# Six weight loads moved from behind the join of the engines to ahead of it, in a two-block transformer on one core

**Profile.** The page is one execution under the profiler, slowest core; times in us unless marked ns, Lnnn a source line. Parts: engine busy times, 40 slices in busy tenths (PEclk is TensorE's granted clock), DMA queues, the critical chain, the costliest instruction groups (busy, mean ns, idle before and its releaser), DMA issues. The chain is left out here.

```text
span 1557.8 us, 18069 instructions
## 1 busy us (share of the span) xinstructions
PE 1333.5 (86%) x7128; PEld 847.5 (54%) x7128; DVE 511.9 (33%) x876; ACT 483.2 (31%) x741; POOL 221.8 (14%) x134
## 2 busy tenths in 40 slices
PE   7999999998676666777666667999999999999998
PEld 7778878633122111122122212877888787778886
DVE  5887768310000000000000000644333436643333
ACT  5656564310000000000000000635444467554442
POOL 0010000000000000000000000662322172123221
PEclk9999999999989988778999988999999999999999
DMA  7564437999999999999999999845555464265640
GB/s 243 172 174 119 122 122 284 391 420 428 429 431 430 429 430 430 430 432 429 429 430 430 432 430 421 318 137 189 188 187 190 147 208 137 92 201 171 202 160 28
DMA packets 123841, 446.83 MB, mean 287 GB/s; under 512 B 9224, under 2 KB 61832, under 8 KB 99216
## 3 DMA queue, kind: packets, MB, share of 16 engines
q1 hardware_dynamic: 122160, 445.30, 74.2%
q10 hardware_dynamic: 1632, 0.88, 0.2%
HBM read 445.10 MB, written 1.05 MB: 286 GB/s over the span
## 5 line engine op out<-in xcount | busy, mean ns | idle before, releaser
L1470 PE MATMUL ps<-sb_ring,sb_consts 128*32 128x384 f32 x1776 | 173.8, 530 | 94.4 <-DMA sb_ring<-w_e_up 73.5
L170 PE MATMUL ps<-net_whi,sb_xhi 128*128 128x512 f32 x480 | 189.8, 395 | 1.5 <-DVE sb_xlo L2413 1.0
L172 PE MATMUL ps<-net_whi,sb_xlo 128*128 128x512 f32 x480 | 187.1, 390 | 0.0
L171 PE MATMUL ps<-net_wlo,sb_xhi 128*128 128x512 f32 x480 | 186.9, 389 | 0.0
L1491 PE MATMUL ps<-sb_e_ring,sb_hT 128*32 128x512 f32 x540 | 181.8, 654 | 1.3 <-DMA sb_e_ring<-w_e_down 1.2
L1470 PEld LDWEIGHTS ps<-sb_ring,sb_consts 128*32 128x32 f32 x1776 | 53.8, 115 | 212.7 <-DMA sb_ring<-w_e_up 107.2
L1491 PE MATMUL ps<-sb_mid,sb_hT 128*32 128x512 f32 x180 | 109.6, 774 | 50.6 <-DMA sb_e_ring<-w_e_down 49.7
L1956 ACT ACTIVATE net_whi<-sb_ring 128x2048 fp32r<-128x2048 f32 x64 | 122.3, 1914 | 64.0 <-PE ps L172 61.7
L1571 DVE TENSOR_TENSOR sb_sg<-ps,sb_sg 128x384 f32<-128x384 f32 x16 | 8.9, 557 | 365.4 <-PE ps L1470 365.4
L1969 POOL TENSOR_TENSOR net_wlo<-sb_ring,net_whi 128x2048 fp32r<-128x2048 f32 x20 | 92.2, 4610 | 215.3 <-ACT net_whi L1956 215.3
L1969 DVE TENSOR_TENSOR net_wlo<-sb_ring,net_whi 128x2048 fp32r<-128x2048 f32 x44 | 100.9, 2294 | 51.0 <-ACT net_whi L1956 51.0
(11 more groups left out here) (371 smaller groups left out, 1956.1 us busy)
## 6 DMA issues: line engine op xcount, KB each, us to landing
sb_ring<-w_e_gate SPq DMA_DIRECT2D x63, 1536.0 KB, 36.9
sb_ring<-w_e_up SPq DMA_DIRECT2D x48, 1536.0 KB, 38.0
sb_e_ring<-w_e_down SPq DMA_DIRECT2D x46, 1536.0 KB, 35.1
sb_ring<-ffn_w_gu SPq DMA_DIRECT2D x88, 512.0 KB, 4.5
sb_mid<-w_e_up SPq DMA_DIRECT2D x16, 1536.0 KB, 37.1
sb_mid<-w_e_down SPq DMA_DIRECT2D x15, 1536.0 KB, 32.3
sb_ring<-ffn_w_down SPq DMA_DIRECT2D x22, 1024.0 KB, 4.9
sb_mid<-w_in SPq DMA_DIRECT2D x40, 512.0 KB, 3.6
```

The lines of the kernel that those rows point to most:

```text
L170: pe.matmul(out, hi, whi, start=start, stop=False)
L171: pe.matmul(out, hi, wlo, start=False, stop=False)
L172: return pe.matmul(out, lo, whi, start=False, stop=stop)
L1470: mm = pe.matmul(ps[j * CAP:(j + 1) * CAP, GATE if i < 4 else UP, 0:FJ], xgs[:, k, :], rows[:, q * E_FF + j * FJ:q * E_FF + (j + 1) * FJ], ...
```

**Old kernel.**

| | before |
|---|---|
| median of 3 runs | 1559.61 us (1559.3 to 1564.33) |
| profiled execution, its own time | 1559.61 us |
| its span in the trace | 1557.8 us |
| TensorE busy | 1333.5 us (86%) |
| bytes moved | 446.83 MB, mean 287 GB/s |
| the experts' part of the span | transfers at about 430 GB/s |

**Task.**

```python
def _expert_choice_ffn(x, norm_g, w_router, w_e_gate, w_e_up, w_e_down):
    xn = _rmsnorm(x, norm_g)
    aff = jax.nn.softmax((xn @ w_router).astype(jnp.float32), axis=-1)
    gate, idx = lax.top_k(jnp.swapaxes(aff, 1, 2), cap)        # cap = 32
    xg = xn[bidx, idx]
    h = (jax.nn.silu(jnp.einsum('becd,edf->becf', xg, w_e_gate))
         * jnp.einsum('becd,edf->becf', xg, w_e_up))           # 1024 -> 1536
    yo = jnp.einsum('becf,efd->becd', h, w_e_down) * gate[..., None].astype(xg.dtype)
    return jnp.zeros((B, S, D), yo.dtype).at[bidx, idx].add(yo)

def gmlp_mixer(h, w_in, v_gain, w_sp, b_sp, w_out):
    uv = jax.nn.gelu(h @ w_in)
    u, v = jnp.split(uv, 2, axis=-1)
    v = layer_norm_gain(v, v_gain)
    ...
    z = jnp.einsum('gts,bcsgd->bctgd', w_sp * causal, v)
    z = z + b_sp.T[None, None, :, :, None]
    return (u * z.reshape(B, S, D_GATE)) @ w_out
```

**Patch.** The loop over the six slots, which fills them with the first six granules of the gMLP's stream, is taken out of `gmlp`'s SyncE program and put at the end of the experts' SyncE program, behind the loads of the last down rows and behind a wait until TensorE has used the four gate units of the last expert, which lay in the same memory (`N_EXP - 1` is the last expert, `NS` = 10 counts for each expert, `RING` = 4).

```diff
@@ experts, block.sync
             sp.wait_ge(used, LAST * NS)
             for i in range(2):
                 load_last_rows(sp, m, I, LAST, i)
+            sp.wait_ge(used, (N_EXP - 1) * NS + RING)
+            for g in range(st.slots):
+                st.load(sp, g)
@@ gmlp, block.sync
         def _(sp):
-            for g in range(st.slots):
-                st.load(sp, g)
             sp.dma_start(wsp[:, :, :], I["w_spT"]).then_inc(wsp_in, 16)
             sp.dma_start(gain[:, :], I["a_v_norm_2"][0].partition_broadcast(P)).then_inc(gain_in, 16)
             for g in range(first + st.slots, last + 1 + st.slots):
```

**Effect.** Run time went up by 0.77%.

The changed kernel takes 1572.78 us (median of 4 runs, 1571.64 to 1575.08) against 1560.51 us (1559.3 to 1564.33) of the kernel before on the same chip: a ratio of 1.0077, 95% interval 1.0055 to 1.0098. It is slower by 12.3 us. The profiled execution has a span of 1571.0 us, 13.2 us longer than before.

A forecast was written before the change was run, and what follows sets the result against it. It took the kernel to be bound by transfers where the change acts, with full DMA engines. Sum: 1559.6 + 0 gain + about 0.3 for SyncE's held issues = 1559.9 us, range 1557.5 to 1564.

The forecast's parts named there:

- nothing is gained: Six ring loads moved 17 us earlier: full DMA engines move nothing sooner and nobody waits for them; gain 0 us.
- the order of transfers: DMA queue in the last expert: works in order, so ring loads stand behind the down rows and do not delay them.
- The prediction's way to a slower kernel: Ring loads share bandwidth with down rows, landing up to 9.8 us later; about 1569 us; slower by over 0.3%: 0.14.
- the price of the issues: SyncE before the join: six issues take 10.36 us, ending at 952.3, 6.4 us ahead; cost about 0.3 us in the sum.
- The prediction's other figure: Fuller queue holds SyncE's issues about 20 us, ending near 962, 3 us late at the join; cost 0 to 2.5 us.
- 0.76 us of slack: TensorE before the first down rows: 0.76 us of waiting for their DMA anyhow, set against a 3 us late join.

**Why the prediction was wrong.**

The forecast was 1559.9 us, no measurable difference, with a range up to 1564; the change cost 12.3 us (1572.78 against 1560.51 us, ratio 1.0077).

**The main cause.** SyncE cannot leave the experts' block while its load instructions are held, and all engines join at the block's end before any begins the next. The six loads met a queue with some 28 us of weights ahead of them; they held SyncE from 942.0 to 969.2 us, and TensorE, done with its products at 956.6, stood idle for 13.06 us until 969.6. The join moved from 958.7 to 969.6 us, 10.9 us. With the kernel before left as it was, and only SyncE kept from the join until the last down rows had landed, the kernel took 1574.52 us, a ratio of 1.0079: the whole loss, with nothing loaded early. With only two of the six loads early, so that the held issue ended 0.95 us before VectorE's last product, the time did not move (1562.05 against 1561.85 us, ratio between 0.9982 and 1.0011). With the six loads early, but the same 4.2 MB read in rows of 4 and 8 KB of other weights, the hold was 21.14 us, the join stood at 963.9 us, and the loss was half (ratio 1.0039).

**Right: nothing is gained.** The prediction read from the full DMA engines (429 and 418 GB/s from 955 to 965 us) that the loads would not land sooner in a way that matters, and from ScalarE, which began on the first granule with no idle time, that nobody waited for them. Both held. In the run with the held join these loads were issued at 970.7 us, 29 us later than in the changed kernel, and the loss was that of the join alone.

**Right: the order of transfers holds.** The prediction's way to a slower kernel was that the ring loads would take bandwidth from the last down rows, up to 9.8 us, and it gave about 1569 us for it. The size was near by luck, for the mechanism did not take place: the DMA rate stayed at 428, 419 and 409 GB/s, the four loads of down rows took the same time from issue to landing in both kernels (between 26.2 and 34.0 us), and landed long before TensorE, late from the join, asked for them at 978.5.

**Wrong: the price of the issues, the step that failed.** The prediction named the join as the cost and sized it wrongly: 0 to 2.5 us, with about 0.3 us in its sum, where the join moved by 10.9 us. It took the 10.36 us that the six issues last in the kernel before as their own cost, and laid them from 941.9 to 952.3, ahead of the join. But those 10.36 us were a hold already: with all earlier loads landed the same six issues take 3.24 us. The end of the issues did not depend on their start: they ended at 969.03 us when begun at 958.67, and at 969.18 when begun at 942.02, in both cases 0.8 us before the last down rows landed (969.8 and 970.0 us). Nearly 17 us earlier at the start gave nothing at the end. The kernel before showed this end, 958.67 + 10.36 = 969.03; to move the loads ahead of the join was to move the join there. The queue ahead decides, but it need not be empty: read in rows of 4 and 8 KB, the same bytes were accepted by 963.45 us, 6.8 us before the last down rows landed in that run. What exactly limits the queue stays open. The prediction's other figure, about 20 us of hold by counting packets, ended at 962 where 969.2 was measured, and so priced 3 us in place of 10.9.

The Trainium skill, "Perfetto Trace Analysis", section "DMA Instruction — HWDGE (DVE, Sync)", says that the profiled window of such an instruction lasts until its descriptors have all been generated, and that generation can outgrow the descriptor buffer. The traces are in line with it: the same loads show 3.24 us when all earlier loads had landed and 27.16 us when they had not; whether it was the descriptor buffer that was full, no run here shows.

The Trainium skill, "DMA: Bandwidth & Descriptors", section "Issuing engines are not separate DMA queues", says that the sequencer's time to initiate a DMA "is usually small relative to the DMA itself". Here it was not: the six issues held SyncE for 27.16 us, while 4.2 MB take some 10 us at the 409 to 419 GB/s of that stretch. The measurement decides.

**Wrong: 0.76 us of slack.** The prediction took the 0.76 us idle time before the first down rows, marked as a wait for their DMA, as time in which a late join would be hidden. The same 0.76 us stands before the same weight load in the changed kernel at 978.45, marked as "issue", 8 us after the last rows had landed. It is not a wait for data, and hides nothing.

**Missed: the clock.** The idle time let TensorE's granted clock fall from 1.00 (955 to 960 us) to 0.50 (965 to 975 us), which is 1.2 in place of 2.4 GHz, and the twelve passes of idle products behind the join took 7.36 us in place of 5.42. From the join to the first dense product TensorE needed 20.99 us in place of 18.74: 2.25 us. With 13 idle products put into the wait the clock was 1.00 and the way 18.75 us, and the kernel took 1569.88 us, a ratio whose interval overlaps that of the change. The Trainium skill, "TensorE: Matmul & The Clock Gate", section "What's actually happening", gives 1.2 GHz as the state of an idle engine; by that, the trace agrees. So 10.90 us of join and 2.25 us of clock make up the 13.15 us by which the first dense product came later in these two traces.

The 2.25 us are less sure than the 10.90. With two of the six loads early TensorE waited for 1.01 us only, as in the kernel before, and yet its clock was 0.50 from 955 to 965 us and the same way took 20.23 us. In the kernel before the clock was 0.50 too, from 945 to 955 us, where TensorE ran each unit as it landed, and it was back at 1.00 for the passes. How often the kernel before pays for the clock behind its join no run here shows, so how much of the 2.25 us is the change's own stays open.

**What to carry to other kernels.**

An engine that issues loads can be held by the loads queued ahead (here for 27.16 us, against 3.24 us with none left), and loads put ahead of a point where all engines join move that point to the end of the last hold: look at when the last of the issues ends in the kernel before, not at how long they last, for here a start 17 us earlier left that end where it was. A backlog that keeps the DMA engines full also takes away the reason to issue earlier. Loads that are accepted before the slowest engine arrives cost nothing, here two of six, and gain nothing where nobody waits for them.

**What the runs showed of the hardware.**

The hold of an issue does not go by bytes alone, and it can end before the loads ahead have landed. With the 4.2 MB in 2048 pieces of 2 KB the six issues held SyncE for 27.16 us and the second of them for 15.13; with the same bytes in 768 rows of 4 and 8 KB for 21.14 and 12.79 us; the last of the six was accepted at 963.45, and the last down rows ahead of it landed at 970.2. What limit stands behind it these runs do not settle.

The idle time that the profile puts down to a DMA can be an engine's own issue gap: the 0.76 us before the first down-projection product was there with the data 8 us old.

A join waited for by TensorE can cost more than its length: in 13.06 us of idle time the granted clock fell from 1.00 to 0.50, and the way behind the join was 2.25 us longer than in the kernel before. The long wait is not the only way there: with two of the six loads early TensorE ran the last up unit at a clock of 0.50, waited 1.01 us at the join, and was 1.49 us slower behind it (20.23 us in place of 18.74).
